# The last third of the output projection: another order of thirds, and its sums of squares by products with ones

**Profile.** How to read it: one execution, slowest core, us unless ns; L and a number is a source line. 1 busy time by engine, 2 the same in 40 slices (tenths; PEclk the granted TensorE clock), 3 DMA queues, 4 the chain that set the end, 5 groups by cost and what they waited for, 6 DMA issues and landing times.

```text
span 1627.6 us, 22924 instructions
## 1 busy us (share of the span) xinstructions
PE 1554.1 (95%) x9583; PEld 1431.5 (88%) x9583; DVE 984.8 (61%) x1368; ACT 490.6 (30%) x698; POOL 472.3 (29%) x213
## 2 busy tenths in 40 slices
PE   5889999999999798999899999999999999999996
PEld 2387899999999798899799999999999999999995
DVE  5656134788325347415788638845882886388835
ACT  2584112222442467434422103201220131022203
POOL 1665213211311287053323213222132222132210
PEclk9899999999999899999999999999999999999998
DMA  9753423443636586410101011010110110111102
GB/s 346 269 212 124 180 78 109 168 151 109 214 114 221 192 295 216 135 43 10 53 26 52 29 50 52 27 52 28 51 53 30 50 52 26 52 38 40 52 13 117
DMA packets 111193, 168.10 MB, mean 103 GB/s; under 512 B 6379, under 2 KB 88435, under 8 KB 105971
## 3 DMA queue, kind: packets, MB, share of 16 engines
q1 hardware_dynamic: 109039, 164.24, 29.2%
q10 hardware_dynamic: 2052, 2.40, 0.4%
HBM read 135.35 MB, written 31.27 MB: 102 GB/s over the span
## 4 chain that ended last, share of the span: by engine, by line
PE 56%; DVE 3%; ACT 1%; issue 0%; POOL 0%; ACTq 0%; DVEq 0%
PE psum L231 19%; PE psum L235 18%; PE psum L233 18%; DVE mlp_acc_a L3128 1%; DVE tail_scan_h L3008 1%; PE psum L3232 0%; PE psum L3392 0%; DVE mlp_h_lo L3014 0%; DVE w_raw L3197 0%; DVE mlp_h_lo L3002 0%; DVE mlp_acc_a L3197 0%; DVE tail_x L3152 0%; DVE mlp_h_lo L3059 0%; ACT tail_x L2905 0%; PE psum L3263 0%
## 5 line engine op out<-in xcount | busy, mean ns | idle before, releaser
L231 PE MATMUL psum<-mlp_h_hi,w_hi 128*128 128x384 f32 (+2 forms) x1248 | 304.2, 339 | 5.8 <-DVE mlp_acc_a L3128 3.5
L235 PE MATMUL psum<-mlp_h_hi,w_lo 128*128 128x384 f32 (+2 forms) x1248 | 300.9, 336 | 0.0
L233 PE MATMUL psum<-mlp_h_lo,w_hi 128*128 128x384 f32 (+2 forms) x1248 | 300.8, 336 | 0.0
L3128 DVE SCALAR_TENSOR_TENSOR w_raw<-psum,par,w_raw 128x945 f32<-128x945 f32 (+2 forms) x176 | 214.7, 1220 | 90.8 <-ACT w_raw L2949 87.1
L3128 DVE SCALAR_TENSOR_TENSOR mlp_acc_a<-psum,par,mlp_acc_a 128x945 f32<-128x945 f32 (+2 forms) x176 | 214.4, 1219 | 33.1 <-ACT mlp_acc_a L2949 29.9
L2720 POOL TENSOR_TENSOR w_lo<-w_raw,w_hi 128x2048 fp32r<-128x2048 f32 x32 | 148.2, 4632 | 288.3 <-ACT w_hi L2714 288.3
L231 PEld LDWEIGHTS psum<-mlp_h_hi,w_hi 128*128 128x128 f32 x1248 | 204.8, 189 | 25.1 <-issue 6.3
L235 PEld LDWEIGHTS psum<-mlp_h_hi,w_lo 128*128 128x128 f32 x1248 | 206.0, 189 | 15.4
L233 PEld LDWEIGHTS psum<-mlp_h_lo,w_hi 128*128 128x128 f32 x1248 | 205.9, 189 | 15.4
L3152 DVE SCALAR_TENSOR_TENSOR tail_x<-psum,mod,tail_x 128x384 f32<-128x384 f32 (+1 forms) x192 | 94.8, 515 | 128.4 <-PE psum L235 128.1
L231 PE MATMUL psum<-tail_g_hi,w_hi 128*128 128x384 f32 x480 | 160.3, 334 | 0.0
(11 more groups left out here) (383 smaller groups left out, 2492.9 us busy)
## 6 DMA issues: line engine op xcount, KB each, us to landing
w_raw<-ffn_w_up SPq DMA_DIRECT2D x22, 1024.0 KB, 5.0
filt_ada<-ada_w SPq DMA_DIRECT2D x16, 1024.0 KB, 10.4
w_raw<-w_in SPq DMA_DIRECT2D x13, 1024.0 KB, 5.7
w_raw<-ffn_w_down SPq DMA_DIRECT2D x11, 1024.0 KB, 4.9
scan_rows_spread<-scratch_scan_rows SPq DMA_DIRECT2D x18, 512.0 KB, 5.6
rownorm_ada<-ada_w SPq DMA_DIRECT2D x8, 1024.0 KB, 6.6
rownorm_x<-x_sample SPq DMA_DIRECT2D x8, 512.0 KB, 5.4
scratch_kt<-kt_spec SPq DMA_DIRECT2D x4, 1024.0 KB, 3.9
```

The source lines that it names most:

```text
L231: ins = nc.tensor.matmul(out, wh, x_hi(k, i), start=begin, stop=False)
L233: ins = nc.tensor.matmul(out, wh, x_lo(k, i), start=False, stop=False)
L235: ins = nc.tensor.matmul(out, wl, x_hi(k, i), start=False, stop=end)
L3128: ins = stt(out=out, in0=image(up_at)[:, r0 + dy:r1 + dy, c0 + dx:c1 + dx], scalar=weight(i, loc, t), in1=out, op0=ALU.mult, op1=ALU.add)
```

**Old kernel.**

| what | value |
|---|---|
| median of 3 runs | 1629.43 us (1628.35 to 1631.49) |
| profiled execution, its own time | 1629.58 us |
| span of its trace | 1627.6 us |
| PE busy | 1554.1 us (95%) |
| DVE busy | 984.8 us (61%) |
| ACT busy | 490.6 us (30%) |
| POOL busy | 472.3 us (29%) |
| granted TensorE clock, mean | 0.983 |

**Task.**

```
def _rmsnorm(x, w):
    xf = x.astype(F32)
    y = xf * lax.rsqrt(jnp.mean(xf * xf, axis=-1, keepdims=True) + EPS)
    return (y * w.astype(F32)).astype(x.dtype)
...
    a, val = jnp.split(up, 2, axis=-1)
    x = x + gate_f * ((jax.nn.silu(a) * val) @ p['ffn_w_down'])
...
    y_prompt = _rmsnorm(xp, final_norm_w)
    y_sample = _rmsnorm(xs, final_norm_w)
```

**Change tried.** The thirds of the last down product come in the order 2, 0, 1, so that the third with the prompt is first and the tiles of the middle third are last; tiles are turned and stored in that order. For the six tiles of the first two thirds nothing else changes. For the last third ScalarE squares each feature block of x as soon as it is added (128x384, still with features on partitions), GpSimd adds up the squares of blocks 0 to 6, and TensorE sums over partitions by six products with a column of ones, three tiles times two sources (the running sum and block 7). Then one mean, one root and one reciprocal serve all three tiles. VectorE scales tiles 6, 7 and 8 one behind the other.

```diff
+        sums_so_far, last_square = rows_flat[:, 0:BW], rows_flat[:, 3 * BW:4 * BW]
+
+        def block_square(cb):
+
+            if cb in (0, KD - 1):
+                return last_square if cb else sums_so_far
+            return rows_flat[:, BW * (1 + cb % 2):BW * (2 + cb % 2)]
...
+        LAST_THIRDS = (2, 0, 1)
+        TILES = [3 * b + i for b in LAST_THIRDS for i in range(3)]
+        END = FIRST + 2 * KD
+
         def down_place(m):
 
             j = m % THIRDS
-            return (j // 3, j % 3) if m < FIRST else (j % KD, j // KD)
+            return (j // 3, j % 3) if m < FIRST else (j % KD, LAST_THIRDS[j // KD])
...
             split_lo(pool, unit("e", 0))
+            for cb in range(1, KD - 1):
+                pool.wait_ge(block_squared, cb + 1)
+                if cb >= 2:
+                    pool.wait_ge(block_summed, cb - 1)
+                nc.gpsimd.tensor_tensor(sums_so_far, sums_so_far, block_square(cb), ALU.add).then_inc(block_summed, 1)
...
-            for t in range(NT):
+
+            def square_block(cb):
+                act.wait_ge(added, END + cb + 1)
+                if 3 <= cb < KD - 1:
+                    act.wait_ge(block_summed, cb - 2)
+                nc.scalar.activation(block_square(cb), x[:, cb, third(LAST_THIRDS[2])], ACT.Square).then_inc(block_squared, 1)
+
+            for t in range(6):
                 act.wait_ge(turned, t + 1)
...
                 nc.scalar.activation(root[:, t:t + 1], mean_sq[:, t:t + 1], ACT.Sqrt).then_inc(roots, 1)
+                if t == 2:
+                    square_block(0)
+                if t > 2:
+                    for cb in range(2 * t - 5, 2 * t - 3):
+                        square_block(cb)
+            square_block(KD - 1)
+            act.wait_ge(means, 7)
+            nc.scalar.activation(root[:, 6:NT], mean_sq[:, 6:NT], ACT.Sqrt).then_inc(roots, 1)
...
+            def mean_of_last():
+                dve.wait_ge(last_sums, 1)
+                nc.vector.tensor_scalar(mean_sq[:, 6:NT], ps[:, 6 + END % 2, 0:3], 1.0 / D, EPS, ALU.mult, ALU.add).then_inc(means, 1)
+                dve.wait_ge(roots, 7)
+                nc.vector.reciprocal(rstd[:, 6:NT], root[:, 6:NT]).then_inc(rstds, 1)
+
             def scale_tile(t):
-                dve.wait_ge(roots, t + 1)
-                nc.vector.reciprocal(rstd[:, t:t + 1], root[:, t:t + 1]).then_inc(rstds, 1)
+                if t < 6:
+                    dve.wait_ge(roots, t + 1)
+                    nc.vector.reciprocal(rstd[:, t:t + 1], root[:, t:t + 1]).then_inc(rstds, 1)
+                else:
+                    dve.wait_ge(turned, t + 1)
...
-                if tile_after(t) + 2 >= FIRST + THIRDS:
+                if t == 6:
+                    mean_of_last()
+                elif tile_after(t) + 2 >= FIRST + THIRDS and t < 6:
                     mean_of(t)
...
+                        if t == 6:
+                            pe.wait_ge(block_summed, KD - 2)
+                            pe.wait_ge(block_squared, KD)
+                            for i in range(3):
+                                for src in (sums_so_far, last_square):
+                                    last = nc.tensor.matmul(ps[:, 6 + END % 2, i:i + 1], src[:, i * P:(i + 1) * P], mem["ones"][:, 0:1],
+                                                            start=src is sums_so_far, stop=src is last_square)
+                            last.then_inc(last_sums, 1)
```

More of the change, by code:

```diff
@@ L2564, in output_and_feed_forward @@
         scaled = ph.sem("tile_scaled")
+        block_squared = ph.sem("last_third_squared")
+        block_summed = ph.sem("last_third_summed")
+        last_sums = ph.sem("last_token_sums")
         token_mean = ph.sb("token_mean", [P, NT])
@@ L2767, in _ @@
                 sp.wait_ge(scaled, t + 1)
-                out = io["y_sample"][0, t * P:(t + 1) * P, :] if t < 8 else io["y_prompt"][0]
+                tile = TILES[t]
+                out = io["y_sample"][0, tile * P:(tile + 1) * P, :] if tile < 8 else io["y_prompt"][0]
                 sp.dma_start(out, rows[t % 4]).then_inc(stored[t % 4], 16)
@@ L3195, in scale_tile @@
                     dve.wait_ge(stored[t % 4], 16 * (t // 4))
-                dve.wait_ge(rstds, t + 1)
+                dve.wait_ge(rstds, min(t, 6) + 1)
                 stt(out=halves(rows[t % 4]), in0=tile_banks(t), scalar=rstd[:, t:t + 1], in1=halves(norm_w),
@@ L3390, in _ @@
                             pe.wait_ge(scaled, t - 2)
+                        tile = TILES[t]
                         for k in range(KD):
                             last = nc.tensor.transpose(tile_banks(t)[:, k // 4, (k % 4) * P:(k % 4 + 1) * P],
-                                                       x[:, k, t * P:(t + 1) * P], mem["ident"][:])
+                                                       x[:, k, tile * P:(tile + 1) * P], mem["ident"][:])
                         last.then_inc(turned, 1)
+                        if t == 6:
[6 more added lines that the diff above has]
+                            last.then_inc(last_sums, 1)
 OUTS = [("y_prompt", (1, LP, D)), ("y_sample", (1, LS, D)), ("new_C", (1, 1, 2, HEADS, HD, HD)),
```

**Predicted.** TensorE's products bound the kernel up to the last piece, then a serial chain sets the end; the last scale ends at 1619.25 us against 1619.39, gain and delay cancelling: 1629.3 us, range 1627.4 to 1631.4.

**Effect.** The kernel needs nearly the same time, 0.15% more.

The changed kernel took 1630.73 us (median of 12 runs, 1629.71 to 1634.28), the kernel before, timed beside it, 1628.36 us (1627.03 to 1631.49). The ratio is 1.0015, with a 95% interval of 1.0008 to 1.0022: slower by 2.4 us, within 0.2% but clear of the noise. The profiled execution took 1631.77 us, its span is 1629.5 us.

The account below looks back on a forecast made before the run.

Parts of the forecast that it names:

- the gain at the scales: Last three scales: mean and root no longer lie between them, removing two gaps of 0.60 us, a gain of 1.2 us.
- the later start of the scales: After the last add: squares, GpSimd's adds and products with ones delay the scales' start to 1615.35 us, from 1614.35 before.
- the price of the six products with ones: TensorE's sums over partitions: six products, by 0.87 us for eight turns, take 0.65 us, with handing over 0.85.
- GpSimd's two last adds: Behind ScalarE's late squares: an add of 384 elements takes an estimated 0.90 us, so both end near 1613.8 us.
- The earlier squares and adds: Before the last add: the earlier block squares fit into ScalarE's idle time of up to 2.75 us.
- The prediction's one way to a slower kernel: GpSimd's four late adds take twice the estimate (2.7 us more), products with ones three times (1.3 us): 1633.4 us; chance 0.05.
- The 0.2 us from single adds: Last two adds: each one operation of 0.61 us instead of two of 0.73 together, gaining 0.2 us.
- what follows the last scale: End of the kernel: the last store and the program's end stay as they are.
- handing over: Included with the six products on TensorE: 0.65 us becomes 0.85 us, ending at 1614.65 us.
- mean, root and reciprocal: Between products and scales: 0.7 us, as before from the square's end to the scale, so scales start at 1615.35 us.

**Why the prediction was wrong.**

The forecast was no change: 1629.3 us, 0.1 us under the kernel before, with the gain at the scales and the later start of the scales cancelling. The kernel got slower by 0.15% (1630.73 against 1628.36 us). The time lies inside the range given, 1627.4 to 1631.4 us, and within the 0.2% that had a chance of 0.91; that is owed to the width of both and not to the mechanism, whose gain and delay did not cancel. **The step that failed is the price of the six products with ones, by which TensorE sums the squares over the partitions: the prediction had 0.65 us for them, by turns (128x128 transposes) at the full clock, and they took 2.72 us, as twelve passes with TensorE at half its clock, alone on the path.** TensorE turns one tile after the last add, then waits 1.83 us for GpSimd, and its granted clock was 0.50 (1.2 GHz) when it resumed, in three traces out of three. With TensorE kept busy over that wait by turns that nobody reads, the clock stayed at 1.00, the twelve passes took 1.50 us, and the last scale ended 8.93 us after the last add instead of 10.54. So the fallen clock is the main cause of the loss: in the traces it carries 1.61 of the 2.47 us by which this stretch grew (8.07 us in the kernel before). The six passes beyond the six that were priced carry 0.65 us.

The steps, one by one:

- **The products were priced as six passes; they are twelve.** Here a product of float32 with a column of ones leaves two records of weights and two of products, 0.108 us for each pair at the full clock, as long as one turn (0.109 us); a pass is meant as such a pair. At the full clock, leaving out three of the six products took 0.65 us off the path. The kernel before had a row that shows it: nine products with ones in the earlier normalisation, recorded as eighteen.

```profile
L3263 PE MATMUL psum<-ones,tail_scan_h 128*128 128x1 f32 x18 | 2.3, 242 | 0.0
```

  The Trainium skill, "FP8 and Floating Point Precision", section "TensorE Precision Notes", gives four passes for true FP32; the traces of this kernel show two records for each product, and by these the measured sizes come out. Whether such a record holds more than one of the page's passes, no run here shows.
- **The clock was not in the sum.** The prediction took its price of a pass from a stretch in which TensorE had no wait (8 turns in 0.87 us). Behind the new wait each pass and each turn took twice as long (16 turns 3.46 us), and the turns of tiles 7 and 8, which stand behind the products in TensorE's list, came so late that the last scale waited 0.29 us for them. Where the clock falls was not the same in each execution: with three products left out and the same wait of 1.83 us, one execution still had 1.00 at the products. The Trainium skill, "TensorE: Matmul & The Clock Gate", Part 1, knows the same two levels, 1.2 and 2.4 GHz, and says of the start of a kernel that the number of matmuls at the low one varies from run to run. The traces of the changed kernel show as much of the fall at the end: it came 2.5, 2.4 and 1.3 us after the last add.
- **GpSimd was nearly right.** From the last add over ScalarE's squares and GpSimd's two last adds to the products the prediction had 2.7 us; it took 2.98 us. One add of 384 elements took 1.00 us, not the 0.90 that came from scaling 1152 elements down. The earlier squares and adds fitted into idle time, as forecast. The prediction's one way to a slower kernel (chance 0.05), adds at twice and products at three times their price, came true by half: the products took four times theirs, the adds 1.1 times.
- **The gain at the scales was right but could not all be collected.** The scales follow each other directly: with TensorE kept busy all three take 3.66 us, against 5.04 in the kernel before. In the changed kernel they take 4.05 us: the late turns cost 0.39 us of the gain.
- **The 0.2 us from single adds did not appear.** The prediction had the last two adds shorter, as one operation each instead of two. From the last add ahead of the thirds to the last add of all it took 33.08 us, against 33.11 before and 33.11 with the order of the thirds changed alone. The add before the last one began 30.48 us into this stretch instead of 30.26, after VectorE had waited 0.37 us for TensorE: VectorE was quicker, and the piece was not there.
- **That what follows the last scale stays as it is was wrong by half a microsecond.** The change brings three new semaphores, and the program's end has three more to clear. The trace's records of these clears, on GpSimd, are 74 in 5.17 us without the new sums (kernel before, order alone) and 77 in 5.68 to 5.69 us in all six traces with them: 0.52 us. Three more at the usual step of 0.07 us are 0.21 us of it. The other 0.3 us is a single step: the last of the 77 starts 0.36 to 0.38 us after the one before it, and none of the 74 does. Why that one is late is not shown. The stretch behind the last scale grew from 8.2 to 8.7 us. Outside the records, device time exceeds the span by 2.18 to 2.34 us in the timed executions with the new sums and by 1.86 to 2.03 us in those without: 0.3 us more, whose cause is open.

Added up against the prediction, which put 8.15 us from the last add to the end of the last scale (1611.1 to 1619.25) where it took 10.54: the way to the products 0.28 us over, products and handing over 1.91 over (2.76 against 0.85: 0.7 for the passes, 1.2 for the clock), mean, root and reciprocal 0.05, the scales 0.15 (0.39 for the late turns, less 0.24 by which three scales are quicker than the 3.9 us put for them). The prediction's 8.15 us lay 0.08 above the kernel before, so this stretch grew by 2.47 us; with the 0.5 us at the end this is the 2.9 us by which the profiled stretch grew. The two medians differ by 2.4 us, with an interval of 0.0008 to 0.0022 of the time, about 1.3 to 3.6 us. How many of the timed executions met the low clock at the products was not seen. Their mean granted clock, over the whole span, is 0.9818 in the changed kernel and 0.9842 with TensorE kept busy (means of 12 each), which fits an earlier fall in the timed executions as well; but it is 0.9821 with three products left out, whose trace had the fall behind the products, and so does not tell on which side of them it came. The exact share of the clock in the median stays open; with TensorE kept busy the ratio was 1.0006 (0.9998 to 1.0015) against 1.0015 (1.0008 to 1.0022). With TensorE kept busy and half the products it was 1.0003 (0.9994 to 1.0011).

**What to carry to other kernels.**

A reduction moved to TensorE behind a long wait is to be priced as TensorE will be after that wait: read the granted clock in the stretch, look at what stands between its last dense work and the product, and put independent work that is already there into that place; here the turns of tiles 7 and 8 would be such work, which no run tried. Count the passes of a product from the records of one of its kind in the same trace, not from another instruction of the same width. And a gain of one microsecond in the tail can be spent by what the change adds elsewhere, here half a microsecond in which the program clears its semaphores.

**What the runs showed that was not expected.**

- The clock fell at different points after the same work: 2.5, 2.4 and 1.3 us after the last add in the three traces of the changed kernel, and 4.6 us after it with half the products. In the kernel before and with TensorE kept busy it stayed at 1.00 until TensorE had done its last work, though the wait ahead of the first turn (1.7 us) was the same in all.
- Clearing semaphores is a visible part of the end: from the first clear to the last 5.17 us of the 8.2 us behind the last scale of the kernel before. Three more clears cost 0.52 us, and 0.3 us of that is one late step before the last.
